# The inverse root mean square of the opening, taken on one row and spread by products

## The diff under test

x_root, one row per half, takes the square root of row 0 of the mean. TensorE turns it: four products of 1x128 by 1x1 put the 512 roots into four columns of a PSUM bank. VectorE inverts the 128x4 into x_rs. TensorE then multiplies each column, broadcast to 128x128, by the identity, which gives the 512 inverses on all partitions of the bank that held the mean, and the scalings read them from there. TensorE's order becomes mean 0, turn 0, spread 0, mean 1, turn 1, first up product, spread 1, the other up products. ScalarE takes the first root after one piece of the second weight unit's copies instead of after all three and two squares; VectorE inverts the first half ahead of the low parts of that unit.

```diff
@@ -402,7 +402,8 @@
         up_high = [place_at(f"up_high{w}", kb, [P, 7, NB]) for w, kb in enumerate((152, 108))]
         up_low, up_full = ([place_at(f"{name}{w}", kb, [P, 7, NB], dt) for w, kb in enumerate((166, 122))]
                            for name, dt in (("up_low", F32R), ("up_full", F32)))
-        x_rs = place_at("x_rs", 32, [P, 2, NB], F32)
+        x_root = place_at("x_root", 32, [P, 2, NB], F32)
+        x_rs = place_at("x_rs", 36, [P, 2, NB // P], F32)
         x_sq = [place_at(f"x_sq{i}", kb, [P, 4, NB], F32) for i, kb in enumerate((40, 56, 96, 196))]
         warm = sb("warm", [P, 1])
         early_own = a_own[:].rearrange("p k c -> p (k c)")
@@ -524,7 +525,7 @@
         high_done, w_split = sem("high_done"), sem("w_split")
 
 
-        x_in = {k: sem(f"x_{k}") for k in ("scaled", "sum", "high", "low")}
+        x_in = {k: sem(f"x_{k}") for k in ("scaled", "sum", "high", "low", "rstd")}
         up_loaded = [[sem(f"up_loaded{w}{f}") for f in range(2)] for w in range(2)]
         ffn = {k: sem(f"ffn_{k}") for k in ("done", "sum", "high", "low", "copied", "read", "silued", "hid", "stored", "added")}
         unit_in = {k: sem(f"unit_{k}") for k in ("high", "low")}
@@ -1091,6 +1092,20 @@
                               k == 0, k == KD - 1)
                 done.then_inc(norm["spread"], 1)
 
+            def turn_root(h):
+
+                pe.wait_ge(norm["rooted"], h + 1)
+                for b in range(NB // P):
+                    done = mm(psum[:, h, b:b + 1], x_root[0:1, h, b * P:(b + 1) * P], ones[0:1, :])
+                done.then_inc(x_in["rstd"], 1)
+
+            def spread_x(h):
+
+                pe.wait_ge(norm["inverted"], h + 1)
+                for b in range(NB // P):
+                    done = mm(psum[:, 4 + h, b * P:(b + 1) * P], x_rs[:, h, b:b + 1].to_broadcast([P, P]), ident[:])
+                done.then_inc(x_in["rstd"], 1)
+
             def up_product(v, p):
                 w = v % 2
                 pe.wait_ge(ffn["low"], 3 * v + PIECE_OF[p] + 1)
@@ -1556,9 +1571,14 @@
                     done.then_inc(down_done, 1)
 
             pe.wait_ge(made, 8)
-            for h in range(HALVES):
-                mean_squares(h)
-            for v, p in UP_ORDER:
+            mean_squares(0)
+            turn_root(0)
+            spread_x(0)
+            mean_squares(1)
+            turn_root(1)
+            up_product(*UP_ORDER[0])
+            spread_x(1)
+            for v, p in UP_ORDER[1:]:
                 up_product(v, p)
             for c, k, h in DOWN_ORDER:
                 down_product(c, k, h)
@@ -1622,7 +1642,7 @@
 
             def root_x(h):
                 act.wait_ge(norm["spread"], h + 1)
-                act.activation(x_rs[:, h, :], psum[:, 4 + h, :], ACT.Sqrt, bias=rms_eps[:]).then_inc(norm["rooted"], 1)
+                act.activation(x_root[0:1, h, :], psum[0:1, 4 + h, :], ACT.Sqrt, bias=rms_eps[0:1, :]).then_inc(norm["rooted"], 1)
 
             def high_plain(p, k, h):
 
@@ -1973,12 +1993,11 @@
             high_up(0, 2)
             for q in range(1, X_PARTS):
                 square_x(0, q)
-            for piece in range(3):
+            high_up(1, 0)
+            root_x(0)
+            for piece in (1, 2):
                 high_up(1, piece)
-            for q in range(2):
-                square_x(1, q)
-            root_x(0)
-            for q in range(2, X_PARTS):
+            for q in range(X_PARTS):
                 square_x(1, q)
             high_plain(1, 0, 0)
             root_x(1)
@@ -2074,14 +2093,14 @@
                 return bank_of(key)
 
             def invert_x(h):
-                dve.wait_ge(norm["rooted"], h + 1)
-                dve.reciprocal(x_rs[:, h, :], x_rs[:, h, :]).then_inc(norm["inverted"], 1)
+                dve.wait_ge(x_in["rstd"], 2 * h + 1)
+                dve.reciprocal(x_rs[:, h, :], psum[:, h, 0:NB // P]).then_inc(norm["inverted"], 1)
 
             def scale_x(h, k):
 
-                dve.wait_ge(norm["inverted"], h + 1)
+                dve.wait_ge(x_in["rstd"], 2 * h + 2)
                 dve.scalar_tensor_tensor(out=xs[:, k, half(h)], in0=xs[:, k, half(h)], scalar=vec("norm_ffn1", k),
-                                         in1=x_rs[:, h, :], op0=ALU.mult, op1=ALU.mult).then_inc(x_in["scaled"], 1)
+                                         in1=psum[:, 4 + h, :], op0=ALU.mult, op1=ALU.mult).then_inc(x_in["scaled"], 1)
 
             def block(k, h):
                 return xs[:, k:k + HK, half(h)]
@@ -2504,10 +2523,10 @@
             for piece in range(3):
                 low_up(0, piece)
             up_sums(1)
+            dve.wait_ge(vecs_ready, 16)
+            invert_x(0)
             for piece in range(3):
                 low_up(1, piece)
-            dve.wait_ge(vecs_ready, 16)
-            invert_x(0)
             for k in range(HK + 2):
                 scale_x(0, k)
             low_plain(1, 0, 0)
```

## The computation

```python
def rms_norm(x, g):
    y = x * lax.rsqrt(jnp.mean(x * x, axis=-1, keepdims=True) + RMS_EPS)
    return y * g

h = x + 0.5 * swiglu(rms_norm(x, norm_ffn1), ffn1_w1, ffn1_w3, ffn1_w2)   # d_ff 2816
# then: combined projection, RWKV-7 group and gMLP group, output projection,
# a second SwiGLU, a gated embedding, and a last rms_norm
```

## Baseline

| what | value |
|---|---|
| median of 3 runs | 1159.76 us (1157.99 to 1238.54) |
| the profiled execution's own time | 1161.42 us |
| its span, slowest core (core 1) | 1159.6 us |
| spans of the 8 cores | 1148.5 to 1159.6 us |
| mean granted TensorE clock of the cores | 0.977 to 0.985 |
| busy on core 1 | PE 1099.7 (95%), PEld 904.9, DVE 698.5 (60%), ACT 419.1 (36%) |
| chain that ended last | PE 78%, DVE 11%, ACT 4%, issue 3%, DMA 3% |
| PE busy, tenths, first six of 40 slices (29 us each) | 3 8 8 9 9 9 |
| DVE busy, the same slices | 4 9 9 7 6 7 |

### Its profile

One profiled execution on the slowest core, in us unless ns is written; L12 is line 12 of the kernel. 1 busy time (PEld: TensorE's weight loads), 2 busy tenths in 40 slices (PEclk: granted clock), 3 DMA queues, 4 the chain that ended last, 5 costly groups with the idle time before them and its releaser, 6 DMA issues.

```text
span 1159.6 us, 16143 instructions; the slowest of 8 cores (1148.5 to 1159.6 us)
## 1 busy us (share of the span) xinstructions
PE 1099.7 (95%) x6472; PEld 904.9 (78%) x6472; DVE 698.5 (60%) x969; ACT 419.1 (36%) x541; POOL 54.5 (5%) x64
## 2 busy tenths in 40 slices
PE   3889999999999999899999999999998899999997
PEld 1667888888888888688888888767777899888785
DVE  4997675766776765524324253525858764656887
ACT  4333223313331322222021144354563234337666
POOL 0000000000000000000000023000011200110000
PEclk9899999999999999899999999999999899989999
DMA  7012222232313223842141212110035553699980
GB/s 233 19 55 73 96 87 70 76 109 73 110 73 109 76 70 117 242 167 91 37 163 55 75 44 64 42 38 17 5 74 142 134 130 75 193 344 314 342 329 19
DMA packets 56030, 132.85 MB, mean 115 GB/s; under 512 B 29035, under 2 KB 31083, under 8 KB 50708
## 3 DMA queue, kind: packets, MB, share of 16 engines
q1 hardware_dynamic: 53296, 124.14, 33.5%
q10 hardware_dynamic: 2660, 7.67, 2.5%
HBM read 116.59 MB, written 15.20 MB: 114 GB/s over the span
## 4 chain that ended last, share of the span: by engine, by line
PE 78%; DVE 11%; ACT 4%; issue 3%; DMA 3%; SPq 1%; POOL 0%; DVEq 0%; ACTq 0%
PE psum L1071 18%; PE psum L1072 18%; PE psum L1073 18%; PE psum L1067 16%; PE psum L1062 2%; PE psum L1064 2%; PE psum L1063 2%; DVE sub_t L2295 1%; DVE sub_x L2299 1%; DMA up_full<-in_ffn_up 1%; ACT high_slot L1895 1%; DMA xl_scr<-sub_n 1%; DVE low_slot L2460 1%; DVE xs L2083 1%; DMA x_low<-xl_scr 1%
## 5 line engine op out<-in xcount | busy, mean ns | idle before, releaser
L1071 PE MATMUL psum<-b_high,up_high 128*128 128x512 f32 x616 | 242.7, 394 | 9.5 <-DVE up_low L2133 3.7
L1072 PE MATMUL psum<-b_low,up_high 128*128 128x512 f32 x616 | 242.0, 393 | 0.0
L1073 PE MATMUL psum<-b_high,up_low 128*128 128x512 f32 x616 | 241.9, 393 | 0.0
L1071 PEld LDWEIGHTS psum<-b_high,up_high 128*128 128x128 f32 x616 | 117.0, 190 | 36.3 <-issue 7.5
L1071 PE MATMUL psum<-unit_high,down_high 128*128 128x512 f32 x352 | 138.1, 392 | 5.1 <-DVE down_low L2168 5.1
L1616 ACT ACTIVATE up_high<-up_full 128x1024 fp32r<-128x1024 f32 (+1 forms) x66 | 76.8, 1194 | 179.6 <-DVE up_full L2127 137.4
L1072 PE MATMUL psum<-unit_low,down_high 128*128 128x512 f32 x352 | 137.9, 392 | 0.0
L1073 PE MATMUL psum<-unit_high,down_low 128*128 128x512 f32 x352 | 137.7, 391 | 0.0
L1073 PEld LDWEIGHTS psum<-b_high,up_low 128*128 128x128 f32 x616 | 117.0, 190 | 24.9
L1072 PEld LDWEIGHTS psum<-b_low,up_high 128*128 128x128 f32 x616 | 117.1, 190 | 24.3
L2133 DVE TENSOR_TENSOR up_low<-up_full,up_high 128x1024 fp32r<-128x1024 f32 (+1 forms) x66 | 90.4, 1398 | 3.4 <-ACT up_high L1616 1.0
(11 more groups left out here) (321 smaller groups left out, 1635.2 us busy)
## 6 DMA issues: line engine op xcount, KB each, us to landing
slot<-in_tail SPq DMA_DIRECT2D x17, 2048.0 KB, 14.5
up_full<-in_ffn_up SPq DMA_DIRECT2D x44, 512.0 KB, 3.9
unit_full<-hid_scr SPq DMA_DIRECT2D x11, 1024.0 KB, 7.8
hid_scr<-stage SPq DMA_DIRECT2D x10, 1024.0 KB, 3.9
down_full<-in_ffn_w SPq DMA_DIRECT2D x16, 512.0 KB, 5.4
raw<-in_w_in ACTq DMA_DIRECT2D x13, 512.0 KB, 5.0
raw<-in_w_in SPq DMA_DIRECT2D x9, 512.0 KB, 4.0
xs<-in_xT SPq DMA_DIRECT2D x8, 512.0 KB, 13.3
```

The source lines that it names most:

```text
L1071: pe.matmul(acc, weights_high, high, start=first, stop=False)
L1072: pe.matmul(acc, weights_high, low, start=False, stop=False)
L1073: return pe.matmul(acc, weights_low, high, start=False, stop=last)
```

## On the chip

Change in run time: -0.69%.

The changed kernel takes 1149.96 us (median of 5 runs, 1147.86 to 1151.80) against 1160.07 us of the kernel before (median of 5 runs). The medians differ by 10.1 us. The ratio is 0.9931, with a 95% interval of 0.9904 to 0.9959, which is 8 us: a gain clear of the noise but under 2%. Beside each other once more, on another chip, the ratio was 0.9947 (0.9928 to 0.9966).

The account below looks back on a forecast made before the run. The prediction took a VectorE chain to bound the first 60 us; gains of 2 to 4.5 us in the second half's scalings, most likely 3.5 of 1159.8, carried to the end gave 1156.2 us, range 1152.5 to 1160.0.

Parts of the forecast that it names:

- VectorE bounds the opening: In the first 60 us, ahead of TensorE's long stretch of products, a chain on VectorE was said to set the end.
- The first half gains 3.5 us: First half's scalings: root near 23.4, round trip fitting under 4.23 us of low parts, start near 29.1 instead of 32.66.
- The low clock in the first up product: Ahead of the second spread: product takes some 5.3 us at clock 0.55, gaining 2 us; 4.5 us if TensorE keeps its clock.
- The shift reaches the end: Behind the opening VectorE is nearly gapless until TensorE becomes the limit, so the opening's 2 to 4.5 us should reach the end.
- Nothing is added to it behind the opening: After the opening: the sum held only the opening's 2 to 4.5 us, with no further gain from later stretches.
- a colder late stretch: Later stretch on the slowest core, in the strongest contrary case: second spread lands at 46.5, no gain left, 1161 us.

## Review

### Why the prediction was wrong in size, and where it was right

The forecast was 1156.2 us, 3.5 us less than before, within 1152.5 to 1160.0; measured were 1149.96 us, 10 us less than the kernel before by the medians and 8 us by the ratio, and a ratio of 0.9947 (6 us) when the two were run again. What failed is the end of the sum: it let the shift of the opening reach the end and put at nothing what the late stretch would add to it. The opening itself gave 4.1 us, inside the 2 to 4.5 forecast.

**The main cause of the gain** is VectorE's time in the opening. There VectorE is the chain that everything waits for, and each 128x512 reciprocal held it 3.35 us; inverting 128x4 instead takes 0.18 us. Each half has one. With two such reciprocals put back into the changed kernel, whose results nobody reads, the second half's scalings start 25.2 us after VectorE's first sum on the second weight unit (the milestone from which the times below are counted), as in the kernel before (25.0), where the changed kernel has 21.3. TensorE's clock fell there too, and that delayed the scalings by 0.2 us on one of the four cores read and on none of the others. On one chip the mean span of the cores then rises by 4.8 us on one die and 3.8 on the other, out of a gain of 6.2 and 5.5.

**VectorE bounds the opening: right.** That step was tested from the other side too. In the kernel before, TensorE idled 3.28 us on core 1 ahead of its first up product and was then granted a clock of 0.55; with 13 unread products put into that wait the clock stayed at 1.00, and nothing else moved: the second half's scalings still came at 25.0 us, and the mean core span was 1150.3 us for 1150.6.

**The first half gains 3.5 us: right in kind, 2.9 in size.** The root of one row takes 0.68 us, as forecast. But the round trip did not fit wholly under VectorE's low parts, since VectorE inverts the columns before it takes them up and so must wait for the turn. On core 1 the mean's products ran longer (10.13 us for 9.03), the root started at 24.50 where 23.4 was forecast, and VectorE sat idle 2.12 us for the turned columns. About half of that wait comes with the order itself: in the kernel with the reciprocals put back the root of core 1 did start at 23.40, and VectorE still idled 1.10 us. The scalings started 2.9 us sooner by the milestone, 2.2 on core 1 (30.43 for 32.66). For the second half, root and turn were put at 1.1 us together and took 1.71, from the root at 36.73 to the first up product at 38.44. That product started at 38.44 on core 1 and at 37.54 on core 6, where 37.6 was forecast and 39.81 measured before.

**The low clock in the first up product: the term that was wrong inside the opening.** The sum gave that product 5.3 us at the clock of 0.55, and put 4.5 us of gain at the end of the range for the case that TensorE kept its clock. It did: with idle times of 0.77 us and less ahead of the product, in place of 3.28, its stretch was granted 1.00, and it took 2.86 us, from 38.44 to the spread at 41.30 on core 1, against the 5.3 of the sum. The second spread, which stands behind it, ended at 42.35 and was thus no brake: VectorE came to the scalings at 42.93, behind a difference that had waited 1.90 us for ScalarE's copy. They came 3.7 us sooner by the milestone, 3.4 on core 1. The Trainium skill's page "TensorE: Matmul & The Clock Gate", section "What's actually happening", says that an idle array falls back to half the clock and that activity releases it; the rows agree, 0.55 behind 3.28 us of idling and 1.00 behind 0.77. In the kernel before the clock was worth nothing. In the changed one it can matter, as a product that VectorE waits for is queued behind an up product: at 5.3 us instead of 2.86 the spread would have ended near 44.8, some 2 us behind VectorE, by an estimate from these rows that no run tested.

**The whole needs both parts.** Root and reciprocal sooner, with the full reciprocal, brought the start of the recurrence forward by 1.0 us of 4.1. The row, the columns and the spread with the root in its old place brought 0.1: VectorE then waited 2.69 us for the columns and 2.17 us for the spread. The early root is what hides the round trip over two engines behind the low parts.

**The shift reaches the end: right. Nothing is added to it behind the opening: the step that failed.** The 3.7 us of the opening were 4.1 at 870 us. But from there to the end the first pair of profiled executions differed by another 4.1 us, 274.8 for 270.7, in code that is the same. The forecast named a colder late stretch only as a loss, and did not ask whether the execution it started from already had one. It had: what differed was the granted clock. Core 1 before, core 0 before and core 1 after, busy time by stretch (PE, PEld, DVE, ACT, POOL, granted clock, DMA):

```profile
860.00:1030.00 170.00, 157.13 (x2301) 146.14 (x2300) 113.03 (x283) 58.30 (x113) 29.52 (x28) 0.94 0.55 147
```

```profile
860.00:1030.00 170.00, 161.03 (x2370) 149.03 (x2369) 118.13 (x287) 64.30 (x127) 27.65 (x28) 0.97 0.58 164
```

```profile
860.00:1030.00 170.00, 160.07 (x2338) 147.72 (x2337) 115.37 (x282) 63.97 (x125) 26.67 (x26) 0.97 0.60 166
```

Before, three of the eight cores were granted 0.97 there and five 0.94 to 0.96; after, seven had 0.97 and one 0.96. The three at 0.97 before needed 270.4 us to the end on the mean, the seven at 0.97 after 270.3, and the five colder ones before 277.4. So on cores with the same clock the opening's 4.1 us arrive as they are, and the second 4.1 us is the low clock of five cores. The metric takes the slowest core and so weighs such a stretch most: core 1 needed 280.2 us there before, core 6 273.9 after. On another chip, in four other kernels whose recurrence began when it does in the kernel before (851.7 to 853.3 us by the milestone: only the order changed, the root in its old place, the reciprocals added, TensorE's wait filled), the four cores read had 0.97 there in 14 of 16 cases and 0.96 in the others, and needed 271.0 to 271.4 us to the end. So a late opening does not by itself bring the colder stretch. When the kernels were run again the gain in mean core span was 6.2 and 5.5 us, not the 8.8 of the first pair. Whether the kernel before was colder there in the other executions of the first comparison too is open: three others took 1157.99, 1160.07 and 1164.57 us, much like the traced one, and they left no trace. The Trainium skill's page "TensorE: Matmul & The Clock Gate" says in the same section, "What's actually happening", that the activity monitor runs freely and does not restart with a kernel; that fits cores of one execution that run the same program and get low stretches in different places, but no run here shows that it is the reason.

**What stays open** is 1.5 us or so: the changed kernel with the reciprocals added, in the opening as slow as the kernel before, still has mean core spans that are 1.4 and 1.7 us shorter on two dies, and a standard deviation of the core spans of 2 us where the kernel before has 3. On the chip of the other experiments the mean was 1.6 us shorter as well, but so it was with only the order changed or with the root in its old place, and 1.7 us is the uncertainty there. It was not settled which of the differences that remain brings this, if it is more than scatter.

### What to carry to other kernels

When one engine is the chain of a stretch, cost an operation that works on broadcast data by its free size and ask whether the same values can be laid over the partitions: 512 values repeated on 128 partitions took 3.35 us to invert and four columns 0.18, and TensorE turned them in 1.05 us and spread them in 1.05 to 2.00. Such a round trip over three engines pays only if its start is moved ahead of other work of the waiting engine, so change the order together with the layout. And where a first comparison shows a gain in untouched code, compare the cores that had the same granted clock there before it is put down to the change.

### What the runs showed of the hardware that was not expected

A square root of 1x512 takes ScalarE 0.68 us, and one of 128x512 takes 0.67: here the number of rows costs nothing. A VectorE reciprocal of 128x512 takes 3.35 us, 6.5 ns for each of the 512 elements of a row, where a sum or difference of two 128x512 takes 0.69 us in all, nearly five times less. The Trainium skill's page "VectorE: DVE Perf Modes", section "First, the fixed hardware budget", says that a reciprocal is an iterative division with a repeat count of 8, on a pipe of which an addition needs one slice; the trace has the direction, with a factor of 4.9 by measurement. Small products are dear for their size: the eight matmuls of one column each that turn a row took 1.05 us, as long as the eight of 128 columns that spread it at the full clock (from 41.30 on core 1).
